# A two-layer encoder trunk on eight cores: two more buffer pairs for the weight ring, rows spread by TensorE, unread bytes not loaded, stores from two engines

**Trace summary.** One profiled execution on the slowest core, in us unless ns is written; L12 is line 12 of the kernel. 1 busy time (PEld: TensorE's weight loads), 2 busy tenths in 40 slices (PEclk: granted clock), 3 DMA queues, 4 the chain that ended last, 5 costly groups with the idle time before them and its releaser, 6 DMA issues.

```text
span 307.1 us, 3488 instructions; the slowest of 8 cores (301.7 to 307.1 us)
## 1 busy us (share of the span) xinstructions
PE 270.8 (88%) x1273; PEld 175.8 (57%) x1273; DVE 171.9 (56%) x278; ACT 156.6 (51%) x246; POOL 1.5 (1%) x7
## 2 busy tenths in 40 slices
PE   4799999898999999999999999987999999655562
PEld 4368668566788888888888845963333333111110
DVE  0689999989799999996999215264011000000001
ACT  2599982866798888899987033483100000000000
POOL 0000000000000000010000000000000000000000
PEclk9999999999999999999999999999999999999999
DMA  7999999999989999999999999999999999999951
GB/s 130 329 332 328 339 312 347 335 343 299 333 281 284 316 348 343 340 343 344 344 323 355 340 314 343 349 330 348 340 351 330 352 342 336 308 311 299 302 218 35
DMA packets 16080, 96.66 MB, mean 315 GB/s; under 512 B 1920, under 2 KB 2432, under 8 KB 5824
## 3 DMA queue, kind: packets, MB, share of 16 engines
q1 hardware_dynamic: 16064, 96.45, 95.1%
HBM read 96.18 MB, written 0.26 MB: 314 GB/s over the span
## 4 chain that ended last, share of the span: by engine, by line
PE 52%; DMA 24%; DVE 14%; SPq 4%; issue 2%; ACT 1%; DVEq 0%; ACTq 0%
DMA w_raw<-in_W 17%; PE bank L1272 11%; PE bank L1236 11%; PE bank L1238 10%; PE bank L1237 10%; DMA w_raw_late<-in_W 7%; DVE w_lo L521 4%; PE bank L1550 3%; SPq L554 2%; PE bank L1524 2%; PE bank L1482 1%; DVE hid_lo L885 1%; DVE work L975 1%; DVE work L981 1%; DVE small L902 1%
## 5 line engine op out<-in xcount | busy, mean ns | idle before, releaser
L521 DVE TENSOR_TENSOR w_lo<-w_raw,w_hi 128x1024 fp32r<-128x1024 f32 (+1 forms) x92 | 106.0, 1195 | 5.9 <-ACT w_hi L623 5.6
L623 ACT ACTIVATE w_hi<-w_raw 128x1024 fp32r<-128x1024 f32 (+1 forms) x92 | 92.7, 1040 | 11.2 <-PE bank L1238 8.2
L1236 PE MATMUL bank<-w_hi,xg_hi 128*128 128x512 f32 (+1 forms) x96 | 38.0, 396 | 2.0 <-DVE w_lo L521 1.6
L1236 PE MATMUL bank<-w_hi,hid_hi 128*128 128x512 f32 x96 | 38.5, 401 | 0.7 <-issue 0.6
L1238 PE MATMUL bank<-w_lo,hid_hi 128*128 128x512 f32 x96 | 37.5, 390 | 0.0
L1237 PE MATMUL bank<-w_hi,hid_lo 128*128 128x512 f32 x96 | 37.5, 390 | 0.0
L1237 PE MATMUL bank<-w_hi,xg_lo 128*128 128x512 f32 (+1 forms) x96 | 36.6, 382 | 0.0
L1238 PE MATMUL bank<-w_lo,xg_hi 128*128 128x512 f32 (+1 forms) x96 | 36.6, 381 | 0.0
L1272 PE MATMUL bank<-w_raw,hid 128*64 128x512 f32 x72 | 17.4, 601 | 13.8 <-DMA w_raw<-in_W 13.8
L1201 DVE SCALAR_TENSOR_TENSOR x<-bank,small,x 128x256 f32<-128x256 f32 x2 | 0.9, 480 | 47.5 <-PE bank L1272 47.5
L1272 PE MATMUL bank<-w_raw,xg 128*64 128x512 f32 x104 | 23.4, 596 | 0.0
(11 more groups left out here) (218 smaller groups left out, 293.3 us busy)
## 6 DMA issues: line engine op xcount, KB each, us to landing
w_raw<-in_W SPq DMA_DIRECT2D x65, 1024.0 KB, 14.2
w_raw_late<-in_W SPq DMA_DIRECT2D x14, 1024.0 KB, 24.5
w_raw<-in_W SPq DMA_DIRECT2D x8, 512.0 KB, 30.7
w_raw_late<-in_W SPq DMA_DIRECT2D x6, 512.0 KB, 22.0
w_raw<-in_W SPq DMA_DIRECT2D x2, 768.0 KB, 12.4
w_raw<-in_W SPq DMA_DIRECT2D x4, 256.0 KB, 8.3
memT<-in_memT_d SPq DMA_DIRECT2D x1, 1024.0 KB, 16.2
w_raw<-in_rows_d SPq DMA_DIRECT2D x1, 768.0 KB, 27.8
```

The lines of the kernel that those rows point to most:

```text
L521: eng.tensor_tensor(part(w_lo, h % SPLIT, name), part(w_raw, raw_slot(h), name), part(w_hi, h % SPLIT, name).bitcast(F32), ALU.subtract).t ...
L623: act.activation(part(w_hi, h % SPLIT, name), part(w_raw, raw_slot(h), name), ACT.Copy).then_inc(w_hi_done, 1)
L1236: pe.matmul(o, hi, wh, start=start, stop=False)
```

**Starting point.**

- time, median of 3 runs: 310.27 us (309.75 to 310.37)
- the profiled execution: its own time: 308.99 us
- its span, slowest core (core 2): 307.1 us; all cores 301.7 to 307.1
- busy: TensorE, VectorE, ScalarE: 270.8 us (88%), 171.9 us (56%), 156.6 us (51%)
- moved by the DMA engines: 96.66 MB, mean 315 GB/s
- the loads' queue, share of 16 engines: 95.1%
- chain that ended last: TensorE 52%, DMA 24%, VectorE 14%

**Computes.**

```python
def reference(x, mem, positions, ...):
    for i in range(2):
        h = rms_norm(x, ln_mix[i])
        if i == 0:                       # chunked gMLP spatial gating
            proj = h @ a_w_in[0]         # 1024 -> 768 + 768 + 256
            z = gelu(proj[..., :1536])
            u, v = z[..., :768], layer_norm(z[..., 768:], a_ln_g[0], a_ln_b[0])
            tok = u * (blockwise_causal(a_w_s[0]) @ v + a_b_s[0])
            xq, w_out = proj[..., 1536:], a_w_out[0]
        else:                            # sliding window attention, learned sinks
            proj = h @ b_w_in[0]         # 12 query heads, 3 key and value heads
            q, k = (partial_rope(rms_norm(t, gain), positions) for t, gain in ...)
            tok = swa_gqa_sinks(q, k, v, b_sinks[0])
            xq, w_out = proj[..., 1152:], b_w_out[0]
        cross = memory_cross_attention(xq, mem, ...)   # 4 heads, 256 memory tokens
        x = x + concat([tok, cross]) @ w_out
        h = rms_norm(x, ln_mlp[i])
        x = x + square(relu(h @ w_up[i])) @ w_down[i]  # 1024 -> 4096 -> 1024
    return x
```

**Patch.**

- The ring gets two pairs more in the first layer: x_pair, in whose place xa and kmemT lie otherwise, from the load X_AT (after SV_1), and the end of the scratch area work, from the load WORK_AT (after XO). Loads of the second layer do not use them.
- The layer norm's gains and shifts and two head gains (N_ROWS = 1664 numbers), loaded before to all 128 partitions by the DMA engines, are loaded to one partition; TensorE spreads them by a product with a line of ones, in the turns RB_0, RB_1, MS and AS0, and VectorE and ScalarE copy them out of PSUM.
- The mask's one row that is read is loaded, in place of 128x128 numbers, and the lower half of ws_a.
- The angles of the rotary embedding are computed on VectorE in the first MLP's down part, in place of the first projection; some other small steps on VectorE and ScalarE change places (ScalarE's mean square of x, the memory keys' squares); some of TensorE's filler products (keep_busy) are gone.
- Of the four last stores two are issued by ScalarE.

```diff
-    order += [f"XT0_{i}" for i in range(4)]
+    order += [f"XT0_{i}" for i in range(4)] + ["RB_0"]
     for i in range(2):
...
                 piece(f"P0.{k}", [k], N)
-            order += ["XA_0", "XA_1"]
+            order += ["XA_0", "XA_1", "RB_1"]
             for k in range(SMALL_FIRST, KT, 2):
...
+X_PAIR, WORK_PAIR = RING + 1 + LATE_PAIRS, RING + 2 + LATE_PAIRS
+X_AT, WORK_AT = WIDER + 1, WIDER + 6
+LENT_UNTIL = N_SPLIT // LOAD
+assert N_SPLIT % LOAD == 0
 def ring_of_pairs():
...
             unused.append(RING)
+        if i == X_AT:
+            unused.append(X_PAIR)
+        if i == WORK_AT:
+            unused.append(WORK_PAIR)
         if i == LATE:
...
         else:
+            while i >= LENT_UNTIL and table[oldest][0] in (X_PAIR, WORK_PAIR):
+                oldest += 1
             table.append((table[oldest][0], oldest))
...
         x = sb("x", [P, D])
-        xa = sb("xa", [P, D])
+        x_pair = sb("x_pair", [P, LOAD, PIECE])
+        xa, kmemT = x_pair[:, 0, :], v3(x_pair[:, 1, :], XH)
         memT = sb("memT", [P, KT, MEM])
-        kmemT = sb("kmemT", [P, XH, MEM])
         vmem = sb("vmem", [P, MT, XW])
...
         first, second = Area(work), Area(xa)
+        work_pair = v3(work[:, WORK - LOAD * PIECE:], LOAD)
         sq = first.carve(D)
...
         u0 = first.carve(TOK)
-        angle = v3(u0[:, 0:6 * HALF], 3)
         v0 = second.carve(TOK)
...
         hsq0 = v3(first.carve(2 * N), 2)
+        angle = v3(hsq0[:, 0, 0:6 * HALF], 3)
...
         pT = v3(second.carve(QT * P), QT)
+        line_a = kmemT[:].rearrange("p h m -> p (h m)")[0:1, :]
+        line_b = work[0:1, WORK - (N_ROWS - 2 * N):]
+        ones_line = vmem[0:1, 0, 0:P]
+        row_parts = {"RB_0": [(0, N, 0)], "RB_1": [(N, N, 0)], "MS": [(2 * N, N // 2, N // 2), (3 * N, N_ROWS - 3 * N, N // 4)],
+                     "AS0": [(2 * N + N // 2, N // 2, N // 2)]}
...
+        def copy_rows(copy, name):
+            b = bank(name)
+            for c, n, at in row_parts[name]:
+                dst = ln_rows[:, c:c + n] if c < R_BQ else rows[:, c - R_BQ:c - R_BQ + n]
+                ins = copy(dst, b[:, at:at + n])
+            return ins
         def wait_used(eng, name):
...
+            if slot >= X_PAIR * LOAD:
+                return (x_pair if slot // LOAD == X_PAIR else work_pair), slot % LOAD
             return (w_raw, slot) if slot < RAW + LOAD else (w_raw_late, slot - RAW - LOAD)
...
             eng.wait_ge(w_hi_done, h + 1)
-            eng.tensor_tensor(part(w_lo, h % SPLIT, name), part(w_raw, raw_slot(h), name),
+            eng.tensor_tensor(part(w_lo, h % SPLIT, name), part(*raw_place(raw_slot(h)), name),
                               part(w_hi, h % SPLIT, name).bitcast(F32), ALU.subtract).then_inc(w_lo_done, 1)
+        def store(eng, e, i):
+            c = slice(i * N // 2, (i + 1) * N // 2)
+            eng.dma_start(out[:, e * N + c.start:e * N + c.stop], x3[e * CHUNK:(e + 1) * CHUNK, c]).then_inc(stored, 16)
...
                     wait_free(LOAD * (old + 1) - 1)
-                elif i == WIDER:
+                elif i in (WIDER, X_AT):
                     sp.wait_ge(turn_done, TURN["SV_1"] + 1)
+                elif i == WORK_AT:
+                    sp.wait_ge(turn_done, TURN["XO"] + 1)
                 elif i == LATE:
...
-            sp.dma_start(tabs[:], tabs_d).then_inc(tabs_in, 16)
+            all_rows = rows_d.unsqueeze(0)
+            sp.dma_start(tabs[:, 0:T_MASK], tabs_d[:, 0:T_MASK]).then_inc(tabs_in, 16)
             sp.dma_start(x[:], x_d).then_inc(x_in, 16)
             load_single(0, w_single[0])
+            sp.dma_start(line_a, all_rows[:, 0:2 * N]).then_inc(rows_in, 16)
             for h in range(1, FIRST):
...
             sp.dma_start(pos_i[:], pos_d).then_inc(pos_in, 16)
+            sp.dma_start(line_b, all_rows[:, 2 * N:]).then_inc(more_rows_in, 16)
             for i in range(FIRST // LOAD, 5):
...
                 load(i)
-            all_rows = rows_d.unsqueeze(0).broadcast_to([P, N_ROWS])
-            sp.dma_start(ln_rows, all_rows[:, 0:R_BQ]).then_inc(rows_in, 16)
-            sp.dma_start(rows[:], all_rows[:, R_BQ:]).then_inc(rows_in, 16)
+            sp.dma_start(mask[HD:HD + 1, :], tabs_d[HD:HD + 1, T_MASK:]).then_inc(mask_in, 16)
             sp.dma_start(ws_main, v3(ws_d[:, 0:GROUPS * P], GROUPS)).then_inc(ws_in, 16)
-            sp.dma_start(ws_a, v3(ws_d[:, GROUPS * P:], GROUPS)).then_inc(ws_in, 16)
+            sp.dma_start(ws_a[0:CHUNK], v3(ws_d[0:CHUNK, GROUPS * P:], GROUPS)).then_inc(ws_in, 16)
             for i in range(10, (NP - SINGLES) // LOAD):
...
                 sp.wait_ge(out_ready, i + 1)
-                c = slice(i * N // 2, (i + 1) * N // 2)
-                for e in range(2):
-                    sp.dma_start(out[:, e * N + c.start:e * N + c.stop],
-                                 x3[e * CHUNK:(e + 1) * CHUNK, c]).then_inc(stored, 16)
+                store(sp, 0, i)
             sp.wait_ge(stored, 64)
...
             act.wait_ge(ones_set, 1)
-            act.activation(r_c, ones[:], ACT.Identity)
+            act.activation(r_c, ones[:], ACT.Sqrt)
...
                 splits.upto(pieces)
-            act.wait_ge(x_in, 16)
-            splits.upto(7)
-            mean_square(ms, x[:], sq)
-            splits.upto(8)
-            act.wait_ge(x_squared, 1)
-            root(ms, ms, 1.0 / D)
+                if (what, i) == ("XT0", 3):
+                    act.wait_ge(x_in, 16)
+                    mean_square(ms, x[:], sq)
+                    act.wait_ge(x_squared, 1)
+                    root(ms, ms, 1.0 / D)
             splits.upto(10)
             act.wait_ge(xa_in, 16)
-            act.wait_ge(root_done, 1)
             mean_square(ms_a[0:CHUNK, :], xa[0:CHUNK, :], sq[0:CHUNK, :])
...
             act.wait_ge(r_ready, 2)
+            def to_sbuf(dst, src):
+                return act.activation(dst, src, ACT.Copy)
+            ready("AS0")
+            copy_rows(to_sbuf, "AS0")
             release(act.activation(v0a[a, 0:N - XW], ready("AS0")[a, 0:N - XW], ACT.Gelu, scale=r_a[a, :]), "AS0")
...
             b = wait_turn(act, "MS")
+            copy_rows(to_sbuf, "MS")
             release(act.activation(mem_ms, b[:, 0:MT], ACT.Sqrt, bias=eps, scale=1.0 / D), "MS")
-            act.wait_ge(ln_stats, 2)
-            root(ln_sd[:, 0:1], ln_mv[:, 1:2], 1.0)
-            root(ln_sd[a, 1:2], lna_mv[a, 1:2], 1.0, CHUNK)
-            act.wait_ge(sums_ready, 1)
-            root(n0_ss[:, 0:XH], n0_ss[:, 0:XH], 1.0 / HD)
             act.wait_ge(mem_r_ready, 1)
...
                 release(act.activation(vmem[:, m, :], bank(name)[:, XW:], ACT.Identity, scale=mem_r[:, m:m + 1]), name)
+            act.wait_ge(ln_stats, 2)
+            root(ln_sd[:, 0:1], ln_mv[:, 1:2], 1.0)
+            root(ln_sd[a, 1:2], lna_mv[a, 1:2], 1.0, CHUNK)
+            act.wait_ge(sums_ready, 1)
+            root(n0_ss[:, 0:XH], n0_ss[:, 0:XH], 1.0 / HD)
             splits.through("P3.0")
...
                 wait_read(act, f"OUT0_{h}")
-            mean_square(ms, x[:], work[:, 2 * D:3 * D])
-            splits.through("DN0_0.6")
-            act.wait_ge(sin_arg, 1)
-            act.activation(trig[:], trig[:], ACT.Sin).then_inc(trig_done, 1)
+            wait_read(act, f"UP0_{PANELS - 1}")
+            mean_square(ms, x[:], work[:, 0:D])
             act.wait_ge(mem_squared, 1)
...
             ins.then_inc(mem1_scaled, 1)
+            splits.through("DN0_0.12")
+            act.wait_ge(sin_arg, 1)
+            act.activation(trig[:], trig[:], ACT.Sin).then_inc(trig_done, 1)
             splits.upto(N_SPLIT)
...
                 release(act.activation(hid1[:, KT * j:KT * (j + 1), :], v3(wait_turn(act, name), KT), ACT.Square), name)
+            for i in range(2):
+                act.wait_ge(out_ready, i + 1)
+                store(act, 1, i)
...
                 splits.upto(pieces)
+                if (what, i) in (("XT0", 3), ("XA", 1)):
+                    name = "RB_0" if what == "XT0" else "RB_1"
+                    wait_turn(dve, name)
+                    release(copy_rows(dve.tensor_copy, name), name)
             splits.upto(7)
-            angles(lambda: splits.upto(splits.next + 1))
             a = slice(0, CHUNK)
...
             dve.reciprocal(r_bc, ms).then_inc(r_ready, 1)
+            splits.upto(10)
             dve.wait_ge(root_done, 2)
...
             splits.through("M0.2")
-            release(dve.tensor_copy(y_a[:, 0:N - XW], ready("A0", True)[:, 0:N - XW]), "A0")
-            release(dve.tensor_copy(y_a[:, N - XW:], ready("A1", True)), "A1")
             for n in (KT // 2, KT // 4, 1):
...
             ins.then_inc(mem_squared, 1)
+            release(dve.tensor_copy(y_a[:, 0:N - XW], ready("A0", True)[:, 0:N - XW]), "A0")
+            release(dve.tensor_copy(y_a[:, N - XW:], ready("A1", True)), "A1")
...
-            dve_read("P0")
-            dve_read("P1")
+            wait_read(dve, "P0")
+            wait_read(dve, "P1")
```

(50 more changed lines are left out.)

**Estimate beforehand.** The prediction took the weight stream to bound the kernel: 3.1 (bytes) + 2.6 (pairs) + 0.4 (stores) - 0.9 (gap at SV_1) = 5.2 us, so 310.3 - 5.2 = 305.1 us, range 302.3 to 308.3.

**After the run.** Change in run time: -1.4%.

| | before | after |
|---|---|---|
| time, median of 6 runs | 310.13 us (309.75 to 310.81) | 305.32 us (304.96 to 307.8) |
| ratio, 95% interval | | 0.9858 (0.9826 to 0.9891) |
| spans of the profiled execution's cores | 301.7 to 307.1, mean 304.7 us | 298.6 to 305.9, mean 301.9 us |
| last product to the end of the span, mean of the cores | 4.88 us | 3.93 us |
| moved by the DMA engines | 96.66 MB | 95.62 MB |

The changed kernel is 4.8 us faster. Its profiled execution took 307.8 us, the longest of its six runs; in it core 3 began slowly (106 and 244 GB/s in its first two slices, where core 2 has 142 and 282) and ended last.

A forecast was written before the change was run, and what follows sets the result against it.

The forecast's parts named there:

- The end is set by the weight stream: Second layer: TensorE waits 13.8 us for ring weights; what the stream gains earlier reaches the end until that is used up.
- The bytes no longer loaded, 1.0 MB, 3.1 us: Spread rows, half of ws_a and mask leave the stream: 1.0 MB less, 3.1 us at 0.335 MB/us.
- The gaps from 80 to 100 us, 2.6 us, closed by the two pairs: Ring too short at 80 to 100 us, 292 GB/s beside 340; 2 MB of lead closes about 2.6 us of gaps.
- The stream runs dry at the gate SV_1, 0.9 us of new gap: Before SV_1 the stream runs dry some 1.6 us early; SV_1 coming 0.7 us earlier leaves 0.9 us lost.
- The stores, 0.4 us: At the kernel's end, the last two stores go out from two engines, gaining about 0.4 us.
- The forecast way to the other side: ScalarE row copies and RB_0's wait push SV_1 back 6 us; 7.6 us lost against 6.1 won, 311.8 us; slower 0.08.
- The 303.5 us forecast for an SV_1 that comes 3 us earlier: Case at the gate: if SV_1 came 3 us earlier, the time would be about 303.5 us.

**Why the prediction was right in its total, and which terms of the sum were off.**

The main cause of the measured 4.8 us is the stream of weights, and behind it the stores. The stream sets the end, since in the second layer TensorE waits for weights (8.1 us in the ring's places on core 2, 13.8 us before), and the changed kernel's stream is 1.08 MB of weights ahead by 110 us, which is 3.2 us at 0.335 MB/us. The stores, split between SyncE and ScalarE, give 0.94 us more: with all four put back on SyncE the tail from the last product to the end was again 4.87 us, in place of 3.93 us. Together that is 4.1 us, inside the interval of the measured gain (3.4 to 5.4 us). How much of the 3.2 us the end gets is less sure: in the two profiled executions the last weights land 2.1 us earlier, as a mean of the cores. The time forecast was 305.1 us, and 305.32 us was measured; but the sum reached it with terms that were off in both directions, so that it came this close is in part luck.

- *The end is set by the weight stream* holds. The gate is the wait of the loads for the end of the spatial gating (the turn SV_1, at some 66 us), ahead of which the ring gets no further place. With room for one more load of 1 MB ahead of it, the changed kernel's stream was 1.06 MB further at 110 us, 3.2 us, and the time was 3.15 us shorter; as a mean of the cores the span was 2.5 us shorter.
- *The bytes no longer loaded, 1.0 MB, 3.1 us* holds as a size: 96.66 MB became 95.62 MB. As a term of a sum it does not stand alone: of the lead of 1.05 MB that the stream had from it at 60 us, 0.29 MB was left at 70 us, behind the gate. With 1.05 MB of weights that nobody reads put in their place and the pairs kept, the kernel was about 1.4 us slower (ratio 0.9903 in place of 0.9858), not 3.1, and those loads had slowed the stream besides (17.60 MB moved by 60 us, 18.09 MB without them on the same chip). With the pairs taken back, and the bytes still saved, the kernel was within 0.4% of the kernel before (ratio 0.9964, interval 0.9904 to 1.0024), and with the bytes put back as well it was no slower (0.9932, to 0.9982). Bytes saved ahead of a place where the stream runs dry while it waits for room make it run dry sooner.
- *The gaps from 80 to 100 us, 2.6 us, closed by the two pairs* is the right mechanism and nearly the right size. By the share of busy time it was 1.8 us (1.9 us lost at 70 to 110 us became 0.05 us); by the megabytes moved there, 0.79 MB more, it was 2.4 us. Taking the pairs back cost about 3.3 us, or 2.8 us without one run of 315.4 us among its five. The term has a slip in it: 292 beside 340 GB/s is 2.8 us in 20 us, and 2.6 us beside 335.
- *The stream runs dry at the gate SV_1, 0.9 us of new gap* is the step that failed in its size. The gate was named, and SV_1 came 0.5 us earlier (0.2 us in the changed kernel's other profiled execution), where 0.7 us had been assumed; the new gap was 2.4 us (0.5 us lost between 60 and 70 us became 2.9 us, mean of the cores), or 2.3 us by the megabytes. The count of bytes issued and moved had been made on one core, the slowest, whose stream reached the gate with something still to move; five of the others had lost 0.6 to 1.0 us there before the change. But on that one core, too, the loss grew by 1.8 us, twice the term. The gap had been counted up to the opening of the gate alone, and on that core the DMA engines were full again only 2.4 us after SV_1 had ended. A faster stream is not the reason: by 60 us both kernels had moved the same, 18.4 MB.
- *The stores, 0.4 us* was under half of what they gave, 0.94 us. The four issues followed each other on SyncE for 2.46 us; two on each of two engines are done within 1.46 us. The Trainium skill ("Trainium Kernel Development and Optimization", Key Constraints) says that transfers issued by several engines run on the same 16 DMA engines, and that this saves only the time of issuing. The trace agrees: what is saved is that time, and at the end of the program nothing hides it.

So the terms come to 3.1 - 2.3 + 2.4 + 0.9 = 4.1 us by megabytes, or 3.1 - 2.4 + 1.8 + 0.9 = 3.4 us by lost time. Most of the difference lies in the pairs' term: between 70 and 110 us the changed kernel also moved more per busy microsecond, 0.328 in place of 0.323 MB, for a reason that was not isolated. What is left up to the 4.8 us is not settled; the interval of the gain holds both sums. The kernel without the pairs and without the saved bytes was still 0.7% (0.2 to 1.2%) faster than before, of which the stores are 0.3%; whether the order of the small steps or the angles' later place have a part in the rest was not tried by itself.

The forecast way to the other side, SV_1 pushed back by the row copies, did not come: SV_1 was 0.5 us earlier. A new wait of the change, TensorE's for the first line of rows, is at most 1.3 us, on three cores, and lies in the first 16 us. The 303.5 us forecast for an SV_1 that comes 3 us earlier does not follow from the terms, which give 304.2 us when the gap is nothing.

**What to carry to other kernels.**

When a stream of loads sets the end, ask at each place where it waits for room how much is still in flight: bytes saved ahead of a wait at which the stream runs dry come back as a gap there, and only room ahead of that wait turns them into time. Sum the megabytes moved up to a point behind the last such wait, less those nobody reads; that lead, and not the bytes saved, is what the end can get. With one buffer more ahead of the wait, 2.5 of 3.2 us of lead reached it, as a mean of the cores. Count the gap until the DMA engines are full again, not until the wait ends, and count it on all cores, since the core that ends last need not be the one whose stream runs dry first.

**What the runs showed that was not expected.**

- A small buffer at the right place was worth as much as the change's whole stream gain: one pair of 1 MB, used once, ahead of the gate, 3.15 us (304.63 to 301.48 us).
- The stream was slower between 40 and 60 us when other loads stood in it, though its share of busy time was full: with 832 KB of rows loaded to all partitions 6.56 MB were moved there, without them 6.78 MB. That the rows were spread is not shown to be the reason: with 1.05 MB of plain weights in their place, in packets of 4 KB, it was 6.31 MB, beside 6.69 MB without them on the same chip. The Trainium skill ("Perfetto Trace Analysis", DMA Optimizations) says that transfers under 2 KB carry a significant overhead each; these runs do not show it as the reason, as packets under 2 KB fell only from 2432 to 2276 when the rows were no longer spread so.
